# Three weight units in flight, and weight rows 8448 bytes apart

## The diff under test

SyncE, before it issues unit u (from u = 4 on), also waits until unit u-3 has landed. The host puts 256 unused bytes behind each row of a unit, so that rows start 8448 bytes apart, and each DMA reads the first 8192 bytes of every row. The number of bytes moved, the ring of 10 slots and the compute stay as they are. `unit_loaded` is the helper by which the other engines wait for a unit. The last unit is issued in three pieces by the loop below, which is unchanged.

```diff
--- before.py
+++ after.py
@@ -37,6 +37,7 @@
 N = 512
 CT = N // P
 UNIT = 2048
+ROW = UNIT + 64
 BLOCKS = P // OWN
 GN = BLOCKS * N
 GT = GN // P
@@ -88,6 +89,7 @@
 TURNED = PROJECTED + ("yb", "ya", "out", "ple", "gate")
 
 RING = 10
+IN_FLIGHT = 3
 PARTS = 2
 LEAD = 2
 SPLITS = [_u for _u in range(U_END) if UNITS[_u][0] in SPLIT]
@@ -382,8 +384,10 @@
                     sp.dma_start(p_sb[:, :, :], p_own).then_inc(f_loaded, 16)
                 if u >= RING:
                     sp.wait_ge(unit_done, u - RING + 1)
+                if u > IN_FLIGHT:
+                    unit_loaded(sp, u - IN_FLIGHT, 1)
                 if u < U_END - 1:
-                    sp.dma_start(w_st[:, u % RING, :], w_stream[u]).then_inc(w_loaded[u % RING], 16)
+                    sp.dma_start(w_st[:, u % RING, :], w_stream[u, :, 0:UNIT]).then_inc(w_loaded[u % RING], 16)
 
             for i, (c0, c1) in enumerate(zip(LAST_PIECES, LAST_PIECES[1:])):
                 sp.dma_start(w_st[:, (U_END - 1) % RING, c0:c1], w_stream[U_END - 1, :, c0:c1]).then_inc(last_loaded[i], 16)
@@ -1143,7 +1147,9 @@
                 units.append(cut(blocks(block), uk))
         else:
             units.append(cut(blocks(w_ple[:, own]), uk))
-    return np.ascontiguousarray(np.stack(units))
+    rows = np.zeros((U_END, P, ROW), np.float32)
+    rows[:, :, 0:UNIT] = np.stack(units)
+    return rows
 
 
 def kernel(x, p, positions, pre_norm_g, w_in, b_forget, sinks, w_o_fox, w_o_swa, w_out, post_norm_g, w_ple, w_ple_gate):
```

## The computation

```python
h = rms_norm(x, pre_norm_g)
q_a, k_a, v_a, z_a, f_a, q_b, k_b, v_b, z_b, g_a, g_b = split(h @ w_in)
y_a = forgetting_attention(q_a, k_a, v_a, log_sigmoid(f_a + b_forget)) * silu(z_a)   # 8 heads of 128
y_b = sliding_window_attention(rope(q_b), rope(k_b), v_b, sinks) * silu(z_b)         # 16 heads of 64, 2 kv heads
merged = sigmoid(g_a) * (y_a @ w_o_fox) + sigmoid(g_b) * (y_b @ w_o_swa)
x = x + rms_norm(merged @ w_out, post_norm_g)
x = x + sigmoid(x @ w_ple_gate) * (p @ w_ple)
```

## Where the time went without the edit

| what | value |
|---|---|
| time, median of 2 runs | 407.24 us (406.28 to 408.2) |
| the profiled execution: its own time | 407.17 us |
| its span, slowest of 8 cores | 405.4 us (400.4 to 405.4) |
| granted TensorE clock, by core | 0.987 to 0.996 |
| PE busy | 344.2 us, 85% of the span |
| DVE, ACT busy | 98.0 us (24%), 94.4 us (23%) |
| moved by DMA | 132.08 MB, mean 326 GB/s |
| chain that ended last | PE 58%, DMA 37% |

### Its profile

One profiled execution on the slowest core, in us unless ns is written; L12 is line 12 of the kernel. 1 busy time (PEld: TensorE's weight loads), 2 busy tenths in 40 slices (PEclk: granted clock), 3 DMA queues, 4 the chain that ended last, 5 costly groups with the idle time before them and its releaser, 6 DMA issues.

```text
span 405.4 us, 5268 instructions; the slowest of 8 cores (400.4 to 405.4 us)
## 1 busy us (share of the span) xinstructions
PE 344.2 (85%) x2172; PEld 197.6 (49%) x2172; DVE 98.0 (24%) x229; ACT 94.4 (23%) x198; POOL 27.4 (7%) x36
## 2 busy tenths in 40 slices
PE   0388999999999999999999999799665766666886
PEld 0075676394646494737494663673221221221455
DVE  4536224612341602330502020500000110000401
ACT  5624242604241504131503021510100000000101
POOL 3793000000000000000000000000000000000000
PEclk9989999999999999999999999999999999999899
DMA  7999999999999999999999999999999999999971
GB/s 206 322 336 351 335 339 347 345 321 333 344 332 333 346 337 350 343 329 339 338 340 343 338 348 339 344 335 341 333 331 338 343 339 350 336 346 340 337 245 43
DMA packets 19462, 132.08 MB, mean 326 GB/s; under 512 B 2160, under 2 KB 2800, under 8 KB 3952
## 3 DMA queue, kind: packets, MB, share of 16 engines
q1 hardware_dynamic: 19440, 131.76, 96.3%
HBM read 131.49 MB, written 0.26 MB: 325 GB/s over the span
## 4 chain that ended last, share of the span: by engine, by line
PE 58%; DMA 37%; DVE 2%; SPq 1%; ACT 1%; issue 0%; DVEq 0%; ACTq 0%
DMA w_st<-w_stream 37%; PE acc L861 26%; PE acc L867 9%; PE acc L869 8%; PE acc L868 8%; PE sc L975 1%; PE yv L1012 1%; PE tp L953 1%; PE tp L1053 1%; PE tp L1088 1%; PE sc L985 1%; PE yv L1002 1%; DVE w_lo L617 0%; DVE causal L622 0%; PE sc L988 0%
## 5 line engine op out<-in xcount | busy, mean ns | idle before, releaser
L861 PE MATMUL acc<-w_st,h_own 128*64 128x512 f32 x512 | 120.6, 606 | 1.5 <-DMA w_st<-w_stream 1.5
L861 PEld LDWEIGHTS acc<-w_st,h_own 128*64 128x64 f32 x512 | 33.7, 137 | 61.4 <-issue 57.8
L617 DVE TENSOR_TENSOR w_lo<-w_st,w_hi 128x512 fp32r<-128x512 f32 x72 | 45.8, 698 | 39.4 <-ACT w_hi L470 39.4
L867 PE MATMUL acc<-hT,w_hi 128*128 128x256 f32 x160 | 46.6, 291 | 4.9 <-DVE w_lo L617 4.9
L861 PE MATMUL acc<-w_st,gates 128*64 128x512 f32 x128 | 31.1, 601 | 18.0 <-DMA w_st<-w_stream 18.0
L869 PE MATMUL acc<-hT,w_lo 128*128 128x256 f32 x160 | 45.2, 283 | 0.0
L868 PE MATMUL acc<-hT,w_hi 128*128 128x256 f32 x160 | 45.2, 283 | 0.0
L470 ACT ACTIVATE w_hi<-w_st 128x512 fp32r<-128x512 f32 x72 | 39.4, 621 | 24.6 <-DMA w_st<-w_stream 23.4
L861 PE MATMUL acc<-w_st,yT 128*64 128x512 f32 x128 | 30.7, 600 | 13.4 <-DMA w_st<-w_stream 13.4
L867 PE MATMUL acc<-w_hi,hT 128*128 128x256 f32 x128 | 36.5, 285 | 2.1 <-DVE w_lo L617 2.1
L868 PE MATMUL acc<-w_lo,hT 128*128 128x256 f32 x128 | 36.0, 281 | 0.0
(11 more groups left out here) (146 smaller groups left out, 234.5 us busy)
## 6 DMA issues: line engine op xcount, KB each, us to landing
w_st<-w_stream SPq DMA_DIRECT2D x121, 1024.0 KB, 21.3
xr<-x_rest SPq DMA_DIRECT2D x2, 768.0 KB, 8.8
w_st<-w_stream SPq DMA_DIRECT2D x3, 512.0 KB, 12.8
own_sb<-x_own SPq DMA_DIRECT2D x1, 538.5 KB, 5.1
w_st<-w_stream SPq DMA_DIRECT2D x2, 256.0 KB, 25.2
small_sb<-small SPq DMA_DIRECT2D x1, 256.0 KB, 10.7
out_y<-gated SPq DMA_DIRECT2D x1, 128.0 KB, 3.9
out_y<-gated SPq DMA_DIRECT2D x2, 64.0 KB, 1.6
```

The costliest lines, as they stand in the source:

```text
L617: dve.tensor_tensor(w_lo[:, u % RING, piece(i)], w_st[:, u % RING, piece(i)], w_hi[:, h % PARTS, piece(i)].bitcast(F32), ALU.subtract).the ...
L861: r_ = pe.matmul(out_[b * OWN:(b + 1) * OWN, :], lhs, w_st[:, u % RING, at_ + b * n:at_ + (b + 1) * n], start=first, stop=last)
L867: pe.matmul(out_, lhs[0], rhs[0], start=start, stop=False)
```

## Measured

The kernel now needs 0.7% less time.

| | before | after |
|---|---|---|
| time, median | 406.89 us (12 runs) | 404.04 us (13 runs) |
| ratio after / before | | 0.993, 95% interval 0.9909 to 0.995 |
| span of the profiled execution, slowest core | 405.4 us | 401.1 us |
| spans of the 8 cores | 400.4 to 405.4 us | 398.6 to 401.1 us |

The kernel became 0.7% faster, 2.85 us by the medians. The forecast was 402 us. Slow executions, such as the one of 429.84 us among the 12 before, count in the medians and not in the ratios.

A forecast was written before the change was run, and what follows sets the result against it. The prediction took the weight stream to bound the kernel: 385 us of stream at 343 GB/s plus 17 us of start and tail gave 402 us, range 391 to 412.

The forecast's parts named there:

- the term it was built on: Weight stream: rate rises from about 339 to 343 GB/s, so the stream takes 385 us in place of 390.
- The stream binds the kernel: Whole kernel: the weight stream sets the time, 132.08 MB at about 339 GB/s taking 390 of 407 us.
- no idle time: TensorE in the stretch to 280 us: never idle, because its work there is nearly as long as the stream.
- The queue of three does not run dry: DMA queue with three units in flight: two remaining units, 6.2 us of transfers, hide a new transfer's reaction time.
- cover: DMA queue after unit u-3 lands: 2.7 us or more left beyond the reaction time of a new transfer.
- What can gain is the rate alone: Weight stream: closer engines and rows not 8192 bytes apart may collide less in memory; 343 GB/s expected, 385 us.
- a danger of the shallow queue: Queue of three: engines drift apart by more than two spare units, and quick ones run dry at each unit.
- Start and tail are the other 17 us: Both ends of the kernel: 17 of 407 us outside the stream, kept unchanged in the forecast.
- The other side: Queue of three: drifting engines run dry, rate falls to 331 GB/s, 416 us; chance of a slower kernel 0.10.

## Review

### Why the prediction was right in direction, nearly twice too large, and for the wrong reason

The main cause of the outcome: SyncE's wait, before it issues unit u, for the landing of unit u-3 keeps the 16 DMA engines of a core within about 2.5 us of each other, so the weight stream ends on all of them nearly at once. With this wait alone, rows 8192 bytes apart, the kernel took 404.56 us against 406.8 (ratio 0.9938, 0.9915 to 0.996); with wait and spacing it took 404.04 against 406.89 (0.993, 0.9909 to 0.995). In the profiles, over all 8 cores, the first 20 MB took the same time and the rate behind them was the same; the stretch from 125 MB to the last landing fell from 23.9 to 21.0 us. The mean time for which the engines stand idle before the last landing fell from 4.5 to 1.3 us, 3.2 us less, and the medians of the time fell by 2.85. The forecast of 402 us came near the measured 404.04 by luck: the term it was built on gave nothing, and one that it had not priced gave the gain.

- **The stream binds the kernel: right.** TensorE's last wait ends when the last unit but one lands, and from there it has 3.73 us of matmuls without a pause in both kernels. That landing moved from 397.8 to 393.4 us on the slowest cores of the two profiles, and from 395.3 to 392.6 us in the mean of the 8 cores. One reading beside it was too strong: TensorE had "no idle time" from 220 to 280 us, where the row has it busy for 57.94 of 60 us. Nothing in the sum hangs on it.
- **The queue of three does not run dry: right.** A unit was expected to land about 9 us after its issue and to leave 2.7 us of cover or more. The median is 9.2 us (21.3 before), and the DMA share is 0.99 or 1.00 in the stretches from 220 to 340 and from 384 to 392 us. The cover itself was not measured.
- **"What can gain is the rate alone": this step failed.** It priced 343 GB/s in place of 339, 5 us, from engines that are held closer together and collide less in memory. They were held closer together, but the rate between 20 and 125 MB was 338.1 GB/s before and 337.5 after, so this term was nothing. What paid was the end of the stream. The Trainium skill, "HBM Reference", Specifications, puts the share of each core at about 358 GB/s when both cores of a pair stream. The 338 of this case is 94% of it; by that figure the rate had an estimated 6% to give at most, and no run here came above 339.3 in the mean of its cores.
- **The drift of the engines stood in the prediction only as a danger of the shallow queue.** It was a cost of the deep one, already paid. It could have been read ahead. The statement that, after the first slices, "every slice is 9 tenths or more DMA-busy and moves 321 to 351 GB/s" leaves out the last two of 40, which have 7 and 1 tenths and 245 and 43 GB/s, and the stretch from 392 to 396 us has a DMA share of 0.41 at 164 GB/s. After the change, with engines that end nearly together, the last two slices have 339 and 133 GB/s. "Start and tail are the other 17 us" took this hole for a fixed cost.
- **The other side, 416 us through quick engines running dry, did not come with the wait from the start.** It came for a moment when the wait was switched on late. With the wait only over the last 17 of 123 units, rows 8192 bytes apart, the one profile (of the slowest execution) has a core whose engines were 10.5 us apart and whose DMA fell to 98 GB/s for 4 us; a core with 4.4 us fell to 336 only. The ratio was 0.9971 (0.994 to 1.0001), although the last unit's spread was as small as with the wait throughout. The same late wait with rows 8448 bytes apart gave 0.9938 (0.9915 to 0.996), as good as the wait throughout; its engines were 3.8 to 7.5 us apart.
- **How long the wait acts matters.** With it only in the first half, up to unit 60 (rows 8192 bytes apart), the spread grew again to 4.1 us in the last unit, and the ratio was 0.997 (0.9943 to 0.9997). Its interval overlaps that of the wait throughout (0.9915 to 0.996), so the loss is likely and not shown by the times alone.

The spacing is settled only in part. Alone, with no wait for unit u-3, it gave 0.9964 (0.9945 to 0.9982), half of the gain; on top of the wait it adds nothing that shows (0.993 against 0.9938, intervals overlapping). In its one profile the engines stand idle for less time before the last landing (3.2 us against 4.5) and the rate is 0.3% higher. Whether it reads faster or drifts less isn't shown: with the wait, the kernel with the spacing had the lower rate of the two (337.5 against 338.8 GB/s). The Trainium skill, "DMA: Bandwidth & Descriptors", in its table of latency and other measured facts, tells of row pitches of 512 KiB and more that cost up to half the rate, and of padding: at a pitch of 4 MiB, 4 KiB more restored the full rate and 192 bytes more did not. No run here has such a pitch; at 8 KiB, padding by 256 bytes changed the rate by 0.3% or nothing.

### What to carry to other kernels

A stream over 16 DMA engines ends when its slowest engine ends. If the DMA share fades over the last slices and does not drop, look at the landings of one transfer on its engines, and try fewer transfers in flight, with enough left to cover the reaction time: here three of 1 MB, 9.2 us from issue to landing, at an unchanged rate. Only seven and three were measured, so where the best number lies is open. Holding it from the first transfer on is the safe choice. Closing the drift late cost 2.4 us where the engines were far apart, about what it saved, and 1.0 us where they were less so. The whole effect here is 0.7%.

### What the runs showed of the hardware that was not expected

- The 16 engines that serve one queue drift apart through the whole kernel when seven transfers are in flight: the time from the first to the last landing of a 1 MB unit grew from a mean of 2.2 to 4.8 us, by core (units 8 to 20), to 5.0 to 11.4 us (units 100 to 121). With three in flight it stayed at 1.8 to 3.1 us.
- When few engines are left, they speed up little. In the kernel with the wait over the last 17 units, a share of 0.23 moved 98 GB/s, which is 26.6 GB/s for each busy engine (98 / (16 x 0.23)); with all 16 busy it is 21.2 (339 / 16). The stragglers here were a quarter faster than in the full stream, and the rest of what the other engines left unused was lost to the core.
- One queue with three 1 MB transfers in flight reaches the same 338 GB/s as one with seven, with all 8 cores streaming.
